# Both ends of a one-core hybrid diffusion step: modulation, token transposes and two feature tiles in one block, and the last LayerNorm beside the last expert

**Profiler page.** The page is one execution under the profiler, slowest core; times in us unless marked ns, Lnnn a source line. Parts: engine busy times, 40 slices in busy tenths (PEclk is TensorE's granted clock), DMA queues, the critical chain, the costliest instruction groups (busy, mean ns, idle before and its releaser), DMA issues. The chain is left out here.

```text
span 4701.4 us, 90340 instructions
## 1 busy us (share of the span) xinstructions
PE 4113.0 (87%) x39565; PEld 3436.3 (73%) x39565; DVE 2558.8 (54%) x3169; ACT 1867.8 (40%) x2319; POOL 408.3 (9%) x395
## 2 busy tenths in 40 slices
PE   4499999999975989799967998749999999999993
PEld 0499999999975666688856886737777777777772
DVE  2510035444436455456575566386666676767665
ACT  0211133333323545333343443125555555555555
POOL 0300001111110111101010000000010011001100
PEclk7699999999988999899978999569999999999997
DMA  8622233333335767333147564528888888888986
GB/s 323 219 66 71 61 97 119 113 112 108 111 100 147 241 221 246 108 97 98 55 160 259 180 228 173 200 82 293 294 294 307 285 298 292 306 290 297 301 285 255
DMA packets 597047, 915.68 MB, mean 195 GB/s; under 512 B 154834, under 2 KB 364398, under 8 KB 572574
## 3 DMA queue, kind: packets, MB, share of 16 engines
q1 hardware_dynamic: 558268, 831.44, 52.1%
q0 software_dynamic: 9216, 37.75, 3.2%
q10 hardware_dynamic: 29172, 40.72, 2.7%
HBM read 772.10 MB, written 137.68 MB: 194 GB/s over the span
## 5 line engine op out<-in xcount | busy, mean ns | idle before, releaser
L3028 DVE TENSOR_TENSOR ex_lo<-moe_raw,ex_hi 128x2048 fp32r<-128x2048 f32 x384 | 879.8, 2291 | 415.6 <-ACT ex_hi L2974 415.5
L2974 ACT ACTIVATE ex_hi<-moe_raw 128x2048 fp32r<-128x2048 f32 x384 | 736.0, 1917 | 610.9 <-PE ex_bank L2917 388.8
L794 PE MATMUL feat_acc<-proj_hH,feat_wH 128*128 128x384 f32 x2112 | 717.5, 340 | 17.5 <-DVE feat_wL L763 10.4
L794 PE MATMUL feat_acc<-proj_hL,feat_wH 128*128 128x384 f32 x2112 | 708.0, 335 | 0.0
L794 PE MATMUL feat_acc<-proj_hH,feat_wL 128*128 128x384 f32 x2112 | 708.0, 335 | 0.0
L763 DVE TENSOR_TENSOR feat_wL<-proj_raw,feat_wH 128x1024 fp32r<-128x1024 f32 (+1 forms) x88 | 106.7, 1214 | 579.0 <-ACT feat_wH L731 578.9
L794 PEld LDWEIGHTS feat_acc<-proj_hH,feat_wH 128*128 128x128 f32 x2112 | 397.9, 188 | 23.6 <-DVE feat_wL L763 10.8
L794 PEld LDWEIGHTS feat_acc<-proj_hL,feat_wH 128*128 128x128 f32 x2112 | 398.0, 188 | 0.0
L794 PEld LDWEIGHTS feat_acc<-proj_hH,feat_wL 128*128 128x128 f32 x2112 | 397.9, 188 | 0.0
L2917 PE MATMUL ex_bank<-ex_hi,ex_xH 128*128 128x512 f32 x1024 | 328.1, 402 | 14.3 <-DVE ex_lo L3028 12.7
L731 ACT ACTIVATE feat_wH<-proj_raw 128x1024 fp32r<-128x1024 f32 (+1 forms) x88 | 91.8, 1044 | 613.5 <-PE feat_acc L794 611.4
(11 more groups left out here) (483 smaller groups left out, 6823.9 us busy)
## 6 DMA issues: line engine op xcount, KB each, us to landing
moe_raw<-in_w_gate SPq DMA_DIRECT2D x256, 512.0 KB, 7.1
moe_raw<-in_w_up SPq DMA_DIRECT2D x256, 512.0 KB, 9.3
moe_raw<-in_w_down SPq DMA_DIRECT2D x256, 512.0 KB, 7.0
md_slab<-in_w_mod SPq DMA_DIRECT2D x64, 1024.0 KB, 5.6
op_wr<-in_w_out SPq DMA_DIRECT2D x96, 512.0 KB, 6.1
proj_raw<-in_w_in SPq DMA_DIRECT2D x86, 512.0 KB, 3.8
mod_slab<-in_w_mod SPq DMA_DIRECT2D x8, 4096.0 KB, 30.9
scratch_FEAT<-feat_out ACTq DMA_DIRECT2D x43, 576.0 KB
```

Source lines behind the costliest of these rows:

```text
L794: last = pe.matmul(acc[n % 2][:, g, 0:SEG], a[:, part, t, :], b[:, k, cols], start=k == 0 and j == 0, stop=k == KT - 1 and j == 2)
L2974: act.activation(hi[:, n % NS], raw[:, n % NRAW], ACT.Copy).then_inc(hi_made, 1)
L3028: dve.tensor_tensor(lo[:, n % NS], raw[:, n % NRAW], hi[:, n % NS], ALU.subtract).then_inc(lo_made, 1)
```

**Old kernel.**

- median of three runs: 4701.06 us
- span of the profiled execution: 4701.4 us
- PE (TensorE) busy: 4113.0 us, 87%
- DVE (VectorE) busy: 2558.8 us, 54%
- ACT (ScalarE) busy: 1867.8 us, 40%
- POOL (GpSimd) busy: 408.3 us, 9%
- stretch 0 to 116 us: PE 50.70 us busy, granted clock 0.76, 324 GB/s
- stretch 116 to 235 us: PE 54.28 us busy, granted clock 0.64, 219 GB/s
- stretch 280 to 1100 us: PE 812.87 of 820 us busy, granted clock 1.00, 93 GB/s
- stretch 4560 to 4610 us: PE 50.00 of 50 us busy, ACT 29.64, DVE 35.55, 284 GB/s
- stretch 4610 to 4701.4 us: PE 16.54 of 91.4 us busy, granted clock 0.62

**Computes.**

```python
mod = silu(cond) @ w_mod + b_mod                  # (2, 6*2048): one row for context, one for latent tokens
sh1, sc1, gt1, sh2, sc2, gt2 = split(mod, 6)
h = x * (1 + sc1) + sh1                           # latent x has the grid position added
f_a, xb, gb, z, xbc, dt_f, dt_b = split(h @ w_in) # 43 tiles of 128 feature columns
...                                               # three mixers, output projection, LayerNorm, h2
# ec_moe: 16 SwiGLU experts; each picks 2/16 of the tokens, and adds its gated rows to them
aff = softmax(h2 @ router_w); gates, idx = top_k(aff.T, cap)
ye = (silu(h2[idx] @ w_gate) * (h2[idx] @ w_up)) @ w_down * gates
moe = zeros.at[idx].add(ye)
y = LayerNorm(ALPHA * x + gt2 * moe) * ln2_g + ln2_b
```

**Change tried.** The stages `modulation` and `final_norm` are gone. A new function, `opening`, runs ahead of the feature tiles in the projection. It sends the position rows, the nine row tiles of `x` and 32 pieces of 1 MB of `w_mod` through one ring of three 1 MB slots, transposes the token rows unmodulated, multiplies the pieces of `w_mod` between them, turns the modulation rows into columns without DRAM, and modulates and splits one quarter of the model width at a time. TensorE then makes that quarter's share of feature tiles 0 and 1 (`piece`, 18 matmuls of 384 columns for each of 16 row blocks) between the modulation pieces of the next quarters. The sum of x and positions that later stages need is made by GpSimd beside feature tiles 2 to 10.

At the other end `LastRows` takes the LayerNorm into the last expert: two row tiles are loaded from `ACC` once expert 14's rows have landed, and their statistics (ScalarE), scaling (VectorE) and affine part (GpSimd for four of the tiles) stand between the units of expert 15. Each row tile is stored without expert 15's rows; the 128 rows that expert 15 chose are gathered again, summed in SBUF, normalised apart, and written over their places in the output by an indirect transfer at the end. Context products of the last eight units follow each unit at once. The context tile comes last.

```diff
-MOD_FIRST = 2 * D // MW
-
-
-def modulation(nc, d):
...
+EARLY = 2
+def opening(nc, d, xp, hH, hL, acc, raw_load):
+    RING, BLOCKS = 3, KT // QUAD
+    seq = [("pos", 0), ("x", 0)]
+    for i in range(1, NT):
+        seq += [("x", i), ("mod", i - 1)]
+    seq += [("mod", i) for i in range(NT - 1, 2 * QUAD * BLOCKS)]
+    piece_after = {2 * QUAD * (b + 1) + at: QUAD * b + j for b in range(BLOCKS - 1) for j, at in enumerate((2, 4, 5, 7))}
+    with ExitStack() as stack:
+        s = Scope(nc, stack, "hid")
+        ring = s.sb("ring", [P, RING, D])
...
+            for j, (kind, i) in enumerate(seq):
+                if kind == "mod" and i % 8 == 2:
+                    b = i // 8
+                    if b:
+                        sp.wait_ge(eL_made, b)
+                    for f in range(EARLY):
+                        c = TILE_ORDER[f]
+                        sp.dma_start(er[:, f], w[:, QUAD * b:QUAD * (b + 1), c * P:(c + 1) * P]).then_inc(er_in, 16)
+                if j >= RING:
+                    sp.wait_ge(*consumed(*seq[j - RING]))
+                slot, landed = ring[:, j % RING], ring_in[j % RING]
+                if kind == "pos":
+                    sp.dma_start(slot[0:64, 0:D // 2], d["pos"][0:64, D // 2:D]).then_inc(landed, 16)
+                    sp.dma_start(slot[0:TS // 64, D // 2:D], d["pos"].rearrange("(r c) n -> r c n", c=64)[:, 0, 0:D // 2]).then_inc(landed, 16)
+                elif kind == "x":
+                    sp.dma_start(slot, d["x"][tokens(i), :]).then_inc(landed, 16)
+                else:
+                    g, kq = divmod(i, 4)
+                    b, ss = divmod(g, 2)
+                    sp.dma_start(slot.rearrange("p (k n) -> p k n", k=QUAD),
+                                 d["w_mod"].rearrange("(t p) n -> p t n", p=P)[:, QUAD * kq:QUAD * (kq + 1), ss * D + b * MW:ss * D + (b + 1) * MW]
+                                 ).then_inc(landed, 16)
+            for part in range(2):
+                raw_load(sp, 2 * EARLY + part)
...
+            def piece(k):
+                b = k // QUAD
+                if k % QUAD == 0:
+                    pe.wait_ge(eL_made, b + 1)
+                if k % 2:
+                    pe.wait_ge(lo_pool, k // 2 + 1)
+                else:
+                    pe.wait_ge(lo_dve, k // 2 + 1)
+                for f in range(EARLY):
+                    for g in range(NSEG):
+                        for j, (a, h) in enumerate(((eH, hH), (eH, hL), (eL, hH))):
+                            last = pe.matmul(acc[f][:, g, 0:SEG], a[:, b % 2, f, k % QUAD, :], h[:, k, g * SEG:(g + 1) * SEG],
+                                             start=k == 0 and j == 0, stop=k == KT - 1 and j == 2)
+                last.then_inc(piece_done, 1)
+            for j, (kind, i) in enumerate(seq):
+                slot = ring[:, j % RING]
+                pe.wait_ge(ring_in[j % RING], 16 * (j // RING + 1) + (16 if j % RING == 0 else 0))
+                if kind == "pos":
+                    for c in range(8):
+                        pe.transpose(bank(0)[:, 64 * c:64 * (c + 1)], slot[0:64, c * P:(c + 1) * P], ident[0:64, 0:64])
+                    for c in range(8):
+                        last = pe.transpose(bank(1)[:, 16 * c:16 * (c + 1)], slot[0:16, D // 2 + c * P:D // 2 + (c + 1) * P], ident[0:16, 0:16])
+                    last.then_inc(tab_turned, 1)
+                elif kind == "x":
+                    for q in range(4):
+                        n = 4 * i + q
+                        if n == 0:
+                            pe.wait_ge(col_made, 1)
+                        elif n == 1:
+                            pe.wait_ge(row_made, 1)
+                        elif n >= 6:
+                            pe.wait_ge(*emptied(n - 6))
+                        for c in range(4):
+                            k = 4 * q + c
+                            last = pe.transpose(bank(n)[:, c * P:(c + 1) * P], slot[:, k * P:(k + 1) * P], ident[:])
+                        last.then_inc(turned, 1)
+                else:
+                    g, kq = divmod(i, 4)
+                    if i == 0:
+                        pe.wait_ge(sil_made, 1)
+                    if kq == 0 and g:
+                        pe.wait_ge(mod_ev, g)
+                    for c in range(QUAD):
+                        last = pe.matmul(macc[32 * c:32 * c + 32, :], sil[:, QUAD * kq + c, :], slot[:, c * MW:(c + 1) * MW],
+                                         start=kq == 0, stop=kq == 3, tile_position=(0, 32 * c))
+                    last.then_inc(mod_used, 1)
+                    if kq == 3:
+                        pe.wait_ge(mod_ev, g + 1)
+                        if g:
+                            pe.wait_ge(mod_made, g)
+                        else:
+                            pe.wait_ge(bias_in, 32)
+                        for c in range(QUAD):
+                            last = pe.matmul(mt[:, 8 * g + 2 * c:8 * g + 2 * c + 2], ev[:, c * P:(c + 1) * P], sel[:], start=True, stop=True)
+                        last.then_inc(mod_turned, 1)
+                    if i in piece_after:
+                        piece(piece_after[i])
+            for k in range(KT - QUAD, KT):
+                piece(k)
...
+            for kind, i in seq:
+                if kind == "x":
+                    for q in range(4) if i == 0 else (3,):
+                        raw_group(i, q)
+                if kind != "mod":
+                    continue
+                g, b = i // 4, i // 8
+                if i % 4 == 3:
+                    act.wait_ge(mod_used, i + 1)
+                    if g:
+                        act.wait_ge(mod_turned, g)
+                    act.activation(ev[:], macc[:], ACT.Copy).then_inc(mod_ev, 1)
+                if i % 8 == 3:
+                    act.wait_ge(er_in, 32 * (b + 1))
+                    if b >= 2:
+                        act.wait_ge(piece_done, QUAD * (b - 1))
+                    act.activation(eH[:, b % 2], er[:], ACT.Copy).then_inc(eH_made, 1)
+                if i % 8 == 7:
+                    for k in range(QUAD * b, QUAD * (b + 1)):
+                        act.wait_ge(h_made, k + 1)
+                        act.activation(hH[:, k], xp[:, k], ACT.Copy).then_inc(hi_made, 1)
...
+            def h(k):
+                for c, cols in enumerate((slice(0, TC), slice(TC, T))):
+                    last = dve.tensor_scalar(xp[:, k, cols], xp[:, k, cols], mod[:, 1, k, c:c + 1], mod[:, 0, k, c:c + 1], ALU.mult, ALU.add)
+                last.then_inc(h_made, 1)
+            def low(k):
+                dve.wait_ge(hi_made, k + 1)
+                dve.tensor_tensor(hL[:, k], xp[:, k], hH[:, k], ALU.subtract).then_inc(lo_dve, 1)
...
+                if i % 4 == 3:
+                    ks = slice(QUAD * b, QUAD * (b + 1))
+                    dve.wait_ge(mod_turned, g + 1)
+                    dve.wait_ge(bias_made, 1)
+                    dve.tensor_tensor(mod[:, g % 2, ks], mt[:, 8 * g:8 * g + 8].rearrange("p (k c) -> p k c", c=2),
+                                      bias[:, g % 2, ks].unsqueeze(2).broadcast_to([P, QUAD, 2]), ALU.add).then_inc(mod_made, 1)
+                if i % 8 == 7:
+                    dve.wait_ge(mod_made, g + 1)
+                    if b == 0:
+                        dve.wait_ge(ev_act, 3 + NT)
+                        dve.wait_ge(ev_dve, 3 * (NT - 1))
+                        dve.wait_ge(ev_pool, NT - 1)
+                    k = QUAD * b
+                    h(k)
+                    h(k + 1)
+                    low(k)
+                    h(k + 2)
+                    h(k + 3)
+                    low(k + 2)
...
+            for k in range(1, KT, 2):
+                pool.wait_ge(hi_made, k + 1)
+                pool.tensor_tensor(hL[:, k], xp[:, k], hH[:, k], ALU.subtract).then_inc(lo_pool, 1)
...
-        with ExitStack() as inner:
-            s1 = Scope(nc, inner, "hid")
...
+        opening(nc, d, xp, hH, hL, acc, raw_load)
...
+                raw_load(sp, 2 * EARLY + 2)
+                for n in range(EARLY, FT):
                     for part in range(2):
                         u = 2 * n + part
                         if u + 3 < 2 * FT:
-                            sp.wait_ge(low, u + 2)
+                            sp.wait_ge(low, u + 2 - 2 * EARLY)
                             raw_load(sp, u + 3)
+                        t = n - EARLY + part
+                        if part == 0 and 1 <= t < NT:
+                            sp.wait_ge(x0_made, t)
+                            sp.dma_start(d["X0"][t * P:(t + 1) * P, :], xs).then_inc(x0_out, 16)
+                        if part == 1 and t <= NT:
+                            if t > 1:
+                                sp.wait_ge(x0_out, 16 * (t - 1))
+                            if t < NT:
+                                sp.dma_start(xs, d["x"][t * P:(t + 1) * P, :]).then_inc(sum_in, 16)
+                                sp.dma_start(ps, d["pos"][(t - 1) * P:t * P, :]).then_inc(sum_in, 16)
...
```

(143 more changed lines are left out.)

295 lines of the change are left out of this document (136 added, 159 removed).

**Predicted.** Transfers, then row tiles, bind the opening; TensorE is the limit from the first feature product on. 98 us from the opening plus net 25 at the end (35 gained, 10 lost) give 123 us: 4578 us, range 4550 to 4612.

**After the run.** Run time went down by 2.6%.

The changed kernel takes 4584.1 us (median of 4 runs, 4583.29 to 4585.06) against 4708.65 us for the kernel before in the same comparison (4693.19 to 4718.39): a ratio of 0.9742, interval 0.972 to 0.9763, so faster by 124.6 us. (The median of 4701.06 us that the prediction started from was that of the first three of these four runs.) The prediction was 4578 us, range 4550 to 4612. The span of the profiled execution is 4583.3 us against 4701.4, a difference of 118.1 us.

The account below looks back on a forecast made before the run.

Parts of the forecast that it names:

- 98 us from the opening: Opening: tile 2 starts about 108 us earlier, of which 98 is taken after stalls on one instruction stream.
- 25 us from the end: Kernel's end: 35 us gained behind the last expert's last output, 10 us lost in the last expert, net 25 us.
- The opening bounds the start of the feature tiles, and what it saves reaches the end.: Opening: TensorE is the limit from the first feature product on, so about 108 us saved should reach the end.
- The start of tile 2: Feature tiles: tile 2 starts near 153 us instead of near 262 us.
- 10 us off for stalls: Opening: stalls on one instruction stream lower the gain from about 108 to 98 us.
- that of the transfers: Opening: weights and tokens take 117 us at 387 GB/s, estimated 128 with the gaps of a three-slot ring.
- The last expert is 10 us longer.: Last expert: six more megabytes of transfers, squares on ScalarE and SyncE's wait lengthen it by 10 us.
- the squares on ScalarE: Last expert: squares on ScalarE between splits, one of three causes of the 10 us lengthening.
- Behind the last output 74.8 us shrink to 40.: Kernel's end: five row tiles (24 us), some 6 us backlog and 10 us last indirect write: 40 us, gain 35.
- SyncE standing in front of the last four units.: Last expert: SyncE waits there until tile 0 is stored, one of three causes of the 10 us lengthening.
- The rival outcome: Ring hardly overlaps, tile 2 at 280 us, SyncE's waits cost 45 us: 4730 us; slower by over 0.5%: 0.02.

**Why the prediction was right, and which of its terms were wrong.**

The kernel became faster by 124.6 us (4584.1 against 4708.65 us). The main cause is the new opening: alone, with the old end, it took 4590.5 us where the kernel before took 4704.5 us, 114.0 us less. The new end alone gave 5.6 us (4698.9 us). The prediction of 4578 us stood on 98 us from the opening and 25 us from the end. Its total was right, but partly by luck: the end was overrated by about 20 us, and about 20 us came from a stage that it did not look at. Without those the profiled execution would have taken about 4603 us: inside the range of 4550 to 4612 us still, but with an end that gave a fifth of what was forecast.

**The opening bounds the start of the feature tiles, and what it saves reaches the end.** Right. Tile 2 was complete at 194.4 us instead of 287.3, 93.0 us earlier, and the last feature tile was copied out 92.3 us earlier. TensorE is busy in nearly all of the stretch between (792.55 of 800 us from 200 to 1000 us), so nothing was given back there. The start of tile 2 was put at 153 us, 14 us too early: its first matmul came at 167.5 us. The prediction then took 10 us off for stalls, which is how 108 became 98, and 93 came. The term that was too small is that of the transfers: 128 us were allowed for 45.1 MB, the 117 us at the old stage's 387 GB/s and some gaps, but the last modulation product ended at 145.7 us. Through a ring of three slots of 1 MB, with token rows and weights in turn, 311 GB/s were moved over the first 150 us, against 387 with four slots of 4 MB. No run changed the ring alone, so how much of this is its depth stays open. In the first 71 us the transfers are the limit (DMA engines 0.93 busy), in the 89 us after them TensorE is, with 79.7 us busy.

**The last expert is 10 us longer.** Wrong: it grew from 93.4 to 119.1 us, by 25.7 us. The prediction had added transfers, the squares on ScalarE and SyncE's wait; it left out that GpSimd, now working on SBUF beside VectorE, slows VectorE down. A split of a weight unit (`ex_lo`, 128x2048) takes 2.29 us on VectorE alone and about 6.5 us while GpSimd multiplies a row tile. With GpSimd's two instructions on each of four tiles cut to 2 columns, the last expert took 106.4 us, 12.7 us less, and the part behind it 3.1 us less; the kernel took 4564.6 us, 19.5 us less, of which these two give 15.8. GpSimd is the largest part. Without the 4 MB of early loads (gain, bias and two row tiles) it took 113.9 us, 5.2 us less. With ScalarE's statistics cut to 2 columns it took 119.5 us, so they were not what held it. Some 8 of the 25.7 us are left; as the three parts were taken away one at a time, they may lie in their interplay, and this was not settled.

The Trainium skill has the rule for this in "SBUF — State Buffer", section "Who interferes with whom": VectorE with both inputs in SBUF contends with GpSimd's reads, and whichever was issued first holds the shared ports for the whole instruction. The trace agrees: beside a GpSimd instruction that began 0.16 us earlier and took 4.56 us, VectorE's split grew from 2.29 us to about 6.5 us, and where the split began 0.17 us earlier it kept its 2.29 us and GpSimd's instruction grew to 6.57 us. Two engines that shared bandwidth would both have been slowed.

**Behind the last output 74.8 us shrink to 40.** Nearly right: from 74.3 to 43.2 us, counted from the end of that output (the 74.8 us are from its start). Five row tiles at 4.7 us each, the backlog and the last indirect write were a fair list. Two of the VectorE instructions of one tile took 6.53 and 6.47 us instead of 2.33 and 2.35, beside GpSimd's work on row tile 5; with GpSimd's instructions cut to 2 columns the part was 40.1 us.

**SyncE standing in front of the last four units.** It was listed as a cost and was hardly one. SyncE went on at 4496.55 us with unit 20, and ScalarE's wait for down-projection weights after that was 0.72 us, at 4504.60 us.

**What the prediction lacked: the stages between got 20 us faster.** Of 118.1 us between the two profiles, 93.0 lie in the opening, 5.4 at the end and 19.7 in code that nobody touched, 18.4 of them in the last recurrence stage (386.4 to 368.0 us for the same matmuls). TensorE pauses there at intervals of 1009 matmuls and as many weight loads. With the old opening the pauses are 2.1 to 2.7 us, mostly, and the granted clock falls to 1.2 GHz for some 10 us behind several of them; with the new opening most are 0.3 to 1.5 us, and it mostly stays at 2.4 GHz (0.98 granted over the stage, 0.95 before). Of the 18.4 us, 11.0 are matmuls that ran faster and 7.4 idle time. Forty-five transposes of 16 columns, put where TensorE waits for the first rows anyway, brought the long pauses back: 399.0 us for the stage and 4609.8 us for the kernel, 25.7 us more, with 0.92 of the clock. So the cost hangs on where an instruction stands in TensorE's stream, and the new opening had, by accident, moved the stream to a better place. It does not hang on that alone: in four profiles with one and the same stream the stage took 368.0 to 380.6 us.

The profile gives "issue" as the cause of a pause, and the record goes one step further. The pauses go with the transfers on the instruction queue: all 62 pauses of this stage in the eight profiles end 1.2 to 1.5 us after one of its packets has landed, whether they last 0.3 or 2.8 us. The kernel before has 79130 matmuls and weight loads and 313 such packets, 253 to a packet, and eight packets (2022) make up nearly the 2018 that lie between two pauses. TensorE thus waits at these points for its own instructions, as far as a coincidence in time can show it. Why the wait falls on one packet in eight, and why another place in the stream makes it shorter, no run shows.

The Trainium skill, in "Runtime: NRT & Kernel Launch", section "Terms", says that each engine's instruction memory is refilled in blocks of 16 KiB. The trace agrees in size: the 313 packets have 5.13 MB, 16.4 KB each.

The rival outcome was 4730 us: a ring that hardly overlaps, with tile 2 at 280 us, and 45 us lost in the last expert. Its first half had no part in it: in the first 71 us the DMA engines were busy 0.93 of the time, and tile 2 began at 167.5 us. The last expert did lose 25.7 us, over half of the 45, but not by SyncE's waits.

**What to carry to other kernels.**

Work that goes "beside" a busy stage has to be priced by the engines' shared ports as well as by their idle time: GpSimd was 9% busy before, and giving it a part of the LayerNorm cost 12.7 us of the 31 us that the LayerNorm's move had saved, through VectorE, in the last expert alone. When a change shifts an engine's instruction stream, compare the untouched stages in the two traces before the gain is credited to the change: here some 20 us came from stages that nobody had touched, and 45 small instructions took them back. Judge an experiment by the stretch that it edits: in three experiments on the last expert the stages ahead of it moved by 2.9, 7.5 and 8.5 us.

**What the runs showed of the hardware that was not expected.**

- TensorE pauses in its stream of instructions, mostly 1009 matmuls and 1009 weight loads apart, for 0.3 to 2.8 us. Each of the 62 pauses in the last recurrence stage of eight profiles ended 1.2 to 1.5 us after a 16 KB packet of the instruction queue had landed.
- Behind pauses of 2.24 and 2.41 us the granted clock was 0.50 to 0.53 for 10 us. Behind a pause of 1.52 us at one and the same matmul it was 1.00 in one profile and 0.50 for over 6 us in three others, so the length of the pause alone does not decide it.
- The runs of one kernel lie 22 us apart or more with the long pauses (4595.94 to 4618.22 us with the 45 transposes, 4692.76 to 4715.02 us for the kernel before, 4678.94 to 4707.32 us with the new end alone). With the new opening they lie 2 to 3 us apart in two kernels (4583.29 to 4585.06 us, and 4588.92 to 4592.28 us), but 9 to 13 us in the three with parts of the end cut short, so short pauses alone do not make the time steady.
- VectorE's 128x2048 subtraction of two SBUF operands took 2.29 us alone and about 6.5 us beside GpSimd. GpSimd's own instruction took 4.56 us where it began just ahead of VectorE's, and about 6.5 us where VectorE's was running, about the two engines' times one after the other.
